# Expert weight tiles loaded as two halves of 8 KB rows, each half released from the middle of the tile on

## What was changed

Each expert tile is loaded by two loads, one for the first 8 KB of every partition's row and one for the second. TensorE raises the semaphore twice for a tile, after the middle (the fourth of eight blocks of rows of a gate or up tile, the second of four of an out tile) and at the end; SyncE issues the first half of the tile ten places later after the first signal and the second half after the second. A tile counts as arrived when both halves have (32 instead of 16), so TensorE still waits for the whole tile. The first ten tiles are split in the same way. The part for `rest` is changed alike and is left out here.

```diff
+        def load_half(sp, tile, e, t, h, signal):
+
+            half = slice(h * TILE // 2, (h + 1) * TILE // 2)
+            sp.dma_start(tile[:, half], A["experts"][bass.ds(e, 1), t, :, half].rearrange("a p c -> (a p) c")).then_inc(signal, 16)
+
         def feed_first_expert(sp, e):
...
-                sp.dma_start(ring[:, n, :] if n < RING else extra[n - RING], A["experts"][bass.ds(e, 1), n].rearrange("a p c -> (a p) c")).then_inc(s_slot[n], 16)
+                for h in range(2):
+                    load_half(sp, ring[:, n, :] if n < RING else extra[n - RING], e, n, h, s_slot[n])
...
             def arrived(self, eng, n):
-                eng.wait_ge(self.slot[n % XRING], self.base + 16 * (self.loads[n % XRING] + n // XRING + 1))
+                eng.wait_ge(self.slot[n % XRING], self.base + 16 * self.loads[n % XRING] + 32 * (n // XRING + 1))
 
             def consumed(self, eng, n):
-                eng.wait_ge(self.used, self.base + self.at + n + 1)
+                eng.wait_ge(self.used, self.base + self.at + 2 * n + 2)
...
         def sp_pass(sp, m):
 
             def load(n, e, t):
-                p = m.at + n
                 if n < XRING and m.at:
                     return
-                if n >= XRING:
-                    sp.wait_ge(m.used, m.base + p - XRING + 1)
-                sp.dma_start(m.tile(n), A["experts"][bass.ds(e, 1), t].rearrange("a p c -> (a p) c"))\
-                    .then_inc(m.slot[n % XRING], 16)
+                for h in range(2):
+                    if n >= XRING:
+                        sp.wait_ge(m.used, m.base + m.at + 2 * (n - XRING) + h + 1)
+                    load_half(sp, m.tile(n), e, t, h, m.slot[n % XRING])
...
+                    if j == DC // 2 - 1:
+                        mm.then_inc(m.used, 1)
                 mm.then_inc(m.used, 1)
...
+                    if f == 1:
+                        mm.then_inc(m.used, 1)
                 mm.then_inc(m.used, 1)
```

More of the change, by code:

```diff
@@ L2657, in _ @@
                     for n in range(XRING):
-                        sp.dma_start(main.tile(n), A["experts"][bass.ds(e, 1), n].rearrange("a p c -> (a p) c")).then_inc(s_again, 16)
+                        for h in range(2):
+                            load_half(sp, main.tile(n), e, n, h, s_again)
                 sp_pass(sp, main)
@@ L2687, in _ @@
                     pe.wait_ge(rest.acc, rest.base + 4 * NE)
-                    pe.wait_ge(s_again, AGAIN + 16 * XRING)
+                    pe.wait_ge(s_again, AGAIN + 32 * XRING)
                 pe_pass(pe, main)
```

## The program it belongs to

```python
D_MODEL, N_EXP, TOP_K, E_FF = 1024, 8, 2, 3584

def dense_swiglu(h, w_in, w_out):
    gate, up = jnp.split(h @ w_in, 2, -1)
    return (jax.nn.silu(gate) * up) @ w_out

def moe_swiglu(h, router, w_in, w_out):
    logits = (h @ router).astype(jnp.float32)
    top_val, top_idx = lax.top_k(logits, TOP_K)
    gates = jax.nn.softmax(top_val, -1)
    combine = jnp.einsum('blk,blke->ble', gates, jax.nn.one_hot(top_idx, N_EXP, dtype=jnp.float32)).astype(h.dtype)
    out = dense_swiglu(h, w_in[0], w_out[0]) * combine[..., 0:1]
    for e in range(1, N_EXP):
        out = out + dense_swiglu(h, w_in[e], w_out[e]) * combine[..., e:e + 1]
    return out
```

## The kernel as it stood

| | before |
|---|---|
| time, median of three (lowest to highest) | 1811.69 us (1805.13 to 1811.95) |
| the profiled execution's own time | 1810.69 us |
| its span in the trace | 1809.0 us |
| TensorE busy | 1683.0 us, 93% of the span |
| DMA traffic, whole span | 492.46 MB, 37130 packets, mean 272 GB/s |
| loads of expert tiles | 168, of 2048 KB |
| from issue to landing of an expert tile, median | 29.1 us (ring), 29.6 us (arena) |
| TensorE waiting for an expert tile, after 900 us | longest wait recorded 1.6 us |

### One profiled run, no edit

One profiled execution on the slowest core, in us unless ns is written; L12 is line 12 of the kernel. 1 busy time (PEld: TensorE's weight loads), 2 busy tenths in 40 slices (PEclk: granted clock), 3 DMA queues, 4 the chain that ended last, 5 costly groups with the idle time before them and its releaser, 6 DMA issues. The chain is left out here.

```text
span 1809.0 us, 38752 instructions
## 1 busy us (share of the span) xinstructions
PE 1683.0 (93%) x17182; PEld 1307.8 (72%) x17182; DVE 667.2 (37%) x2042; ACT 294.4 (16%) x672; POOL 60.5 (3%) x94
## 2 busy tenths in 40 slices
PE   6997688899999989999977999999999999999996
PEld 4885577788888868887866995444456996589853
DVE  3534656531000033355442334332244334433343
ACT  2111423211000035455320000000000000000001
POOL 0001412000000000011000000000000000000000
PEclk9999899999999989999978999999999999999999
DMA  9809742204443163101019999999899999999995
GB/s 383 360 30 394 305 188 95 95 25 172 159 167 139 47 244 140 59 2 26 13 38 423 425 425 427 427 428 428 345 427 427 425 425 427 427 425 425 426 427 219
DMA packets 37130, 492.46 MB, mean 272 GB/s; under 512 B 4379, under 2 KB 4540, under 8 KB 7452
## 3 DMA queue, kind: packets, MB, share of 16 engines
q1 hardware_dynamic: 36956, 489.91, 65.6%
HBM read 487.53 MB, written 2.36 MB: 271 GB/s over the span
## 5 line engine op out<-in xcount | busy, mean ns | idle before, releaser
L2564 DVE STREAM_TRANSPOSE arena<-arena 32x64 f32<-32x64 f32 (+2 forms) x896 | 230.9, 258 | 13.3
L2419 PE MATMUL bank<-ring,arena 128*32 128x128 f32 x1440 | 160.7, 273 | 0.0
L2416 PE MATMUL bank<-ring,arena 128*32 128x384 f32 x1440 | 159.6, 489 | 0.5 <-DVE arena L2571 0.5
L2616 DVE TENSOR_TENSOR arena<-bank,arena 128x256 f32<-128x256 f32 (+2 forms) x56 | 28.5, 509 | 354.1 <-PE bank L2419 168.6
L2419 PEld LDWEIGHTS bank<-ring,arena 128*32 128x32 f32 x1440 | 156.6, 110 | 0.3
L1434 PE MATMUL bank<-arena,ring 128*128 128x256 f32 x704 | 153.8, 380 | 2.5 <-DVE arena L335 2.4
L2411 PE MATMUL bank<-ring,arena 128*64 128x256 f32 x1280 | 146.3, 381 | 4.4 <-DMA ring<-in_experts 4.4
L1434 PEld LDWEIGHTS bank<-arena,ring 128*128 128x128 f32 x704 | 133.3, 190 | 22.2 <-issue 2.8
L2538 ACT ACTIVATE arena<-bank 128x256 f32<-128x256 f32 (+2 forms) x56 | 25.3, 452 | 718.5 <-PE bank L2411 295.7
L2411 PEld LDWEIGHTS bank<-ring,arena 128*64 128x64 f32 x1280 | 90.3, 137 | 61.3 <-issue 19.1
L625 PE MATMUL bank<-arena,ring 128*128 128x256 f32 (+1 forms) x416 | 90.5, 380 | 1.5 <-DVE arena L320 1.5
(11 more groups left out here) (448 smaller groups left out, 2445.4 us busy)
## 6 DMA issues: line engine op xcount, KB each, us to landing
ring<-in_experts SPq DMA_DIRECT2D x119, 2048.0 KB, 29.1
ring<-in_stream SPq DMA_DIRECT2D x61, 2048.0 KB, 11.5
arena<-in_experts SPq DMA_DIRECT2D x49, 2048.0 KB, 29.6
xT<-in_xT SPq DMA_DIRECT2D x1, 1024.0 KB, 8.3
arena<-in_s0gd SPq DMA_DIRECT2D x4, 256.0 KB, 4.0
out_sgd<-arena SPq DMA_DIRECT2D x4, 256.0 KB, 3.2
out_y<-arena SPq DMA_DIRECT2D x4, 256.0 KB, 2.5
arena<-in_masks SPq DMA_DIRECT2D x1, 832.0 KB, 9.7
```

The lines of the kernel that those rows point to most:

```text
L2416: nc.tensor.matmul(out[lo:hi, 0:3 * P], h[:, j, lo:hi], w[:, j, 0:3 * P], start=start, stop=stop, tile_position=(0, lo), skip_group_check= ...
L2419: mm = nc.tensor.matmul(out[MID:P, r * P:(r + 1) * P], h[:, j, 32 * r:32 * r + 32], w[:, j, 3 * P:4 * P], start=(start and r == 0), stop=s ...
L2564: ins = V.transpose(dst, src[:, :, g, :])
```

## Measured

New time over old: 1.0147, so slower.

The changed kernel took 1835.88 us (median of four runs, 1832.92 to 1838.78), the kernel before in the same comparison 1810.04 us (median of four, 1805.13 to 1811.95). The ratio is 1.0147, with a 95% interval of 1.0117 to 1.0176: slower by about 26 us, where +3 us were forecast. The profiled execution took 1832.92 us, with a span of 1831.2 us.

A forecast was written before the change was run, and what follows sets the result against it. The prediction took the DMA engines at 425 GB/s to bound nearly all of the expert stage, except the third expert. Smaller rows at +5.5 us less 2.4 us for earlier release gave about +3 us, 1815 us, range 1805 to 1825 us.

The forecast's parts named there:

- SyncE's additional issues hide behind the queue: Whole expert stage: SyncE's extra load issues, like TensorE's extra signals, were taken to add no time.
- The 42 tiles ahead of the third expert, taken as bound by DMA: Expert stage before the 128-token expert: DMA sets the pace, 4.9 us a tile against TensorE's 3.67 us for 64 tokens.
- The price of 8 KB rows: Tiles bound by DMA, 42 ahead of the third expert and 99 behind: up to 0.08 us each, up to 11 us.
- the discount: Halving of the row cost from 11 to 5.5 us, because the early rate was mixed with the program's start.
- the 99 tiles counted there: Tiles behind the third expert that the prediction took as bound by DMA and so paying for smaller rows.
- the prediction's own terms without the discount: Expert stage: smaller rows at the full 11 us, less 2.4 us saved by releasing at the middle.
- The gain of the early release: End of the third expert's dry stretch: half a tile moves earlier, saving half a transfer once, 2.4 us.
- The faster rival: Third expert's dry slices: 8 KB rows cost nothing, up to 8 us return, 1804 us; faster by over 0.5% given 0.07.

## Afterwards

### Why the prediction was wrong

**The step that failed: "SyncE's additional issues hide behind the queue".** The prediction added up transfers and put the engine that issues them at nothing. The first ten tiles are issued at the end of the router's block, and in the traces all engines enter the next block together, 0.4 us after SyncE's last issue. As ten loads of 2 MB, the queue took them in 6.4 us; as twenty loads of 1 MB, it took eleven in 6.5 us and then about one each 2.5 us, the pace at which loads finish, so that SyncE needed 28.4 us. TensorE's wait ahead of the first expert grew from 16.4 to 38.7 us. This is the main cause of the loss, and it is shown from both sides: with only the first ten tiles halved, and every other tile loaded and released as before, the kernel took 1831.5 us against 1811.4 us; with all tiles halved, but the last ten of those twenty loads issued after the block's end, it took 1818.6 us instead of 1835.9 us. In the second run, too, about ten half loads were under way when the engines started, and SyncE was held about as long (29.9 us), so that neither the traffic nor the engines' code waiting behind it explains the delay.

**The 42 tiles ahead of the third expert, taken as bound by DMA: true by a hair, and so no cushion.** These lines of TensorE's timeline of the kernel before are the first product with the first tile and the product with the 43rd, which waited 0.65 us for its load:

```profile
965.46 0.52 PE L2416 MATMUL bank<-ring,arena 128*32 128x384 f32 x3 [0.54 <-DVE arena L2571]
...
1156.87 7.10 PE L2408 MATMUL bank<-ring,arena 128*128 128x512 f32 x16 [0.65 <-DMA ring<-in_experts]
```

So the 43rd tile was there 213.0 us after the first load's issue at 943.87 us. TensorE began 21.6 us after that issue and needs 190.7 us for 42 tiles when it starts late (in the changed kernel, where no load kept it waiting on this stretch, and with only the first ten tiles halved): 212.3 us. The two chains end within a microsecond of each other. The prediction compared a load's 4.9 us with the 3.67 us of a 64-token tile alone; but the first expert has 96-token tiles, and over both experts TensorE takes 190.7 / 42 = 4.5 us for a tile, with the first ten tiles loaded ahead. A delay in either chain passes to the end nearly one to one: of the 23.4 us by which TensorE started later in the changed kernel, measured from the router's last product, 0.7 us were made good. The full DMA queue and the 425 GB/s of this stretch were real, but did not say that TensorE had time to spare. Nor does a DMA share near 1 say that DMA sets the pace. From 1010 to 1110 us of the changed kernel the share is 1.00, but TensorE waits for no load, and the median half (in the ring) lands 7.6 us after its issue, where a whole tile took 28.9 us in the same window before, so that hardly anything is queued. The DMA view after:

```profile
DMA packets 5490, 40.13 MB, mean 401 GB/s; under 512 B 606, under 2 KB 606, under 8 KB 606
...
ring<-in_experts SPq DMA_DIRECT2D x27, 1024.0 KB, 7.6
```

**The price of 8 KB rows: mechanism and estimate right, the discount wrong.** From the rate of early loads with rows of mostly 4 KB the prediction estimated up to 0.08 us for a tile, 11 us for 141 tiles, and then took half, since that rate was mixed with the program's start. Behind the third expert, halves without the early release (and with the first ten tiles whole) cost 8.0 us, which over the 99 tiles counted there is 0.08 us for a tile. In the rate it is 426 GB/s before against 419 after, from 1400 to 1780 us, which is 0.07 us for a tile. The DMA view of the kernel before over that stretch:

```profile
DMA packets 11101, 161.72 MB, mean 426 GB/s; under 512 B 1227, under 2 KB 1227, under 8 KB 1227
```

and of the changed kernel:

```profile
DMA packets 21839, 159.41 MB, mean 419 GB/s; under 512 B 2422, under 2 KB 2422, under 8 KB 2422
```

About twice the packets move 1.4% less in the same time. The Trainium skill, "DMA: Bandwidth & Descriptors", section "Why small descriptors are slow (HBM only)", names a small fixed overhead for each packet; the direction agrees with these two lines, though the section's example is of 256 bytes. Ahead of the third expert, where TensorE starts in time, the 43rd tile comes 215.9 us after the first load's issue instead of 213.0 us (with all tiles halved and ten loads issued behind the block's end): 2.9 us, again 0.07 us for a tile. In the changed kernel itself they cost nothing there, since TensorE was late anyway. With the hold out of the way, in that same run, 7.2 us of the loss were left in the times (1818.6 against 1811.4 us); the prediction's own terms without the discount give 11 - 2.4 = about 9 us.

**The gain of the early release: right in size, on one trace of each kernel.** It was put at half a transfer, 2.4 us, once, at the end of the 128-token expert. With and without the release in the middle, the first ten tiles whole in both, the stretch from that expert's last product to the last tile is 484.8 and 487.5 us: 2.6 us. The times of these two kernels, 1819.7 and 1819.9 us, don't resolve it. The faster rival, by which smaller rows cost nothing and the filled gaps in the DMA stream give back up to 8 us, fails on both counts.

**The sum as it was.** From the router's last product on, the changed kernel's trace is 23.4 - 0.7 + 0.0 + 4.7 = 27.4 us longer, where 4.7 is the rows' cost less the release's gain; its router finished 5.2 us earlier in that execution, and so the spans differ by 22.2 us. The medians differ by 25.8 us; what makes up the difference between the two is not shown. Behind the third expert the prediction's terms come to 5.5 * 99 / 141 - 2.4 = 1.5 us, and 4.7 were measured; the 23 us at the start were not in the sum at all.

### What to carry to other kernels

When loads are split, count the issues as well as the bytes: how many the queue takes before it holds the issuing engine, and what that engine has to do next; above all, whether a block's end, at which all engines meet, comes behind them. In the long stream of loads here a held issuer cost nothing that could be seen beside the smaller rows, but at the meeting point the hold was paid by everyone: put issues that can wait behind it, which here gave back 17 of 26 us. And DMA engines that are busy all the time show no slack in the engine that consumes: add up both chains from a common start, for they may end together.

### What the runs showed of the hardware

The queue of loads from SyncE held the issuer with about nine to ten loads of 128 rows under way, whether they were of 2 MB or of 1 MB. In the changed kernel eleven halves were issued in 6.5 us, in which at 420 GB/s about two can move; in the kernel before, the tenth issue was the first to be held and took 1.6 us. In the steady part of the changed kernel (1400 to 1780 us), the median issue took 1.99 us instead of 0.33, and a load landed 25.9 us after its issue, which is ten transfers of 2.5 us:

```profile
L269 SPq DMA_DIRECT2D ring<-in_experts x109: 332/1991/5073, 1400.5 to 1778.3; - x109
...
DMA to landing us min/median/max: 18.9/25.9/28.3
```

Whether the limit counts loads or rows wasn't tried; here every load has 128 rows. The Trainium skill says in "DMA: Bandwidth & Descriptors", section "Anatomy of one DMA — SWDGE (gpsimd) path": "You can emit a lot of descriptors before the incremental cost shows up". That is said of descriptors made for loads which GpSimd issues, and no run here issues one so; for these loads, issued by SyncE, the hold showed at the tenth to twelfth.
